# Narrow expert items: the first two row blocks of w_up in fp32r products too, weight pieces in slots by a table

## The diff under test

Row blocks 0 and 1 of w_up are split like the others, so each item has twelve pieces in place of ten: eight of w_up and four of w_down. The buffer of a piece is taken from the table `SLOT`, and a rounding waits until both the products and the subtraction of the piece that was there before are done. The bias products come first. Row blocks 0 to 5 are now multiplied over all four banks before the next; row blocks 6 and 7 over banks 2 and 0 and then 3 and 1, each followed by the rest products of blocks 4 to 7 bank by bank. The transposes of the first half of the hidden rows come after all of w_up's products, not ahead of the last bank's rest products. Buffer 0 is released after its rest products. The diff, without the hunks that only rename or count semaphores:

```diff
@@ -60,6 +60,11 @@
 NFULL = 7
 NOBODY = 8192.0
 ROW = D + NE
+NATIVE = 0
+U_PIECES = KT - NATIVE
+AHEAD = 2
+PIECES = U_PIECES + 4
+SLOT = (0, 2, 1, 3, 0, 4, 1, 2, 0, 3, 1, 4)
 
 
 class Map:
...
@@ -138,6 +143,18 @@
             if c < 4:
                 return w_up[0, bass.ds(e, 1), 2 * P * c:2 * P * (c + 1), :].rearrange("e (k p) n -> p (e k) n", p=P)
             return w_down[0, bass.ds(e, 1), 4 * P * (c - 4):4 * P * (c - 3), :].rearrange("e (k p) n -> p (e k) n", p=P)
+
+        def piece_of(buffers, j):
+
+            if j < U_PIECES:
+                k = j + NATIVE
+                return k // 2, rows_of(buffers[k // 2], 2)[:, k % 2, :]
+            c = 4 + (j - U_PIECES) // 2
+            return c, rows_of(buffers[c], 2)[:, (j - U_PIECES) % 2, :]
+
+        def before_in_slot(j):
+
+            return max(q for q in range(j - PIECES, j) if SLOT[q % PIECES] == SLOT[j])
 
         def rows_of(buffer, k):
 
...
@@ -1456,23 +1471,26 @@
 
                 def round_piece(i, j):
 
-                    act.wait_ge(s_fr, 10 * i + j + 1)
-                    if j < 6:
-                        act.wait_ge(s_raw[1 + j // 2], 16 * i + 16)
-                        src = rows_of(raw[1 + j // 2], 2)[:, j % 2, :]
-                        act.activation(wh[j % 5][:], src, ACT.Copy).then_inc(s_ua, 1)
+                    c, src = piece_of(raw, j)
+                    n = before_in_slot(j)
+                    act.wait_ge(s_fr, PIECES * i + PIECES + n + 1)
+                    if n % PIECES < U_PIECES:
+                        act.wait_ge(s_ub, U_PIECES * (i + n // PIECES + 1) + n % PIECES + 1)
                     else:
-                        d = 4 + (j - 6) // 2
-                        act.wait_ge(s_raw[d], 16 * i + 16)
-                        src = rows_of(raw[d], 2)[:, j % 2, :]
-                        act.activation(wh[j % 5][:], src, ACT.Copy).then_inc(s_wa, 2)
+                        act.wait_ge(s_wb, 8 * (i + n // PIECES + 1) + 2 * (n % PIECES - U_PIECES + 1))
+                    act.wait_ge(s_raw[c], 16 * i + 16)
+                    ins = act.activation(wh[SLOT[j]][:], src, ACT.Copy)
+                    if j < U_PIECES:
+                        ins.then_inc(s_ua, 1)
+                    else:
+                        ins.then_inc(s_wa, 2)
 
                 def x_narrow(i):
                     act.wait_ge(s_xt, 4 * i + 2)
-                    act.activation(xw[:], psum[4][:, 0:2 * P].rearrange("p (k t) -> p k t", k=2), ACT.Copy).then_inc(s_xe[0], 1)
-                    act.activation(xh[:, 0:2, :], psum[4][:, 2 * P:].rearrange("p (k t) -> p k t", k=2), ACT.Copy).then_inc(s_xh, 1)
+                    act.activation(xh[:, 0:4 - NATIVE, :], psum[4][:, NATIVE * P:].rearrange("p (k t) -> p k t", k=4 - NATIVE),
+                                   ACT.Copy).then_inc(s_xe[0], 1)
                     act.wait_ge(s_xt, 4 * i + 4)
-                    act.activation(xh[:, 2:, :], psum[5][:].rearrange("p (k t) -> p k t", k=4), ACT.Copy).then_inc(s_xe[0], 1)
+                    act.activation(xh[:, 4 - NATIVE:, :], psum[5][:].rearrange("p (k t) -> p k t", k=4), ACT.Copy).then_inc(s_xe[0], 1)
 
                 def select_up(i):
                     e = act.value_load(tab[0:1, bass.ds(i, 1)], min_val=0, max_val=NE - 1)
...
@@ -1508,23 +1526,23 @@
                         last.then_inc(s_eva, 1)
 
                 def narrow(i, blocks):
-                    for j in range(2, 7):
+                    for j in range(AHEAD, U_PIECES + 1):
                         round_piece(i, j)
                     act.wait_ge(s_pd, i * NCH + 2)
                     select_down(i)
                     if blocks == 1:
                         select_up(i + 1)
+                    round_piece(i, U_PIECES + 1)
                     sigmoid_rows(i, 0)
+                    round_piece(i, U_PIECES + 2)
+                    sigmoid_rows(i, 1)
                     hidden_round(i, 0)
-                    sigmoid_rows(i, 1)
-                    round_piece(i, 7)
-                    round_piece(i, 8)
+                    round_piece(i, U_PIECES + 3)
                     hidden_round(i, 1)
-                    round_piece(i, 9)
                     if blocks == 1:
                         x_narrow(i + 1)
-                        round_piece(i + 1, 0)
-                        round_piece(i + 1, 1)
+                        for j in range(AHEAD):
+                            round_piece(i + 1, j)
                     y_narrow(i)
                     if blocks == 2:
                         x_evac(act, i + 1, 0, blocks)
...
@@ -1784,23 +1804,21 @@
                     dve.tensor_copy(gn[:, 0:1], rows[0][:, bass.ds(e + D, 1)]).then_inc(s_gn, 2)
 
                 def x_rest(i):
-                    dve.wait_ge(s_xh, i + 1)
-                    dve.tensor_tensor(xl[:, 0:2, :], psum[4][:, 2 * P:].rearrange("p (k t) -> p k t", k=2),
-                                      xh[:, 0:2, :].bitcast(F32), ALU.subtract).then_inc(s_xe[1], 1)
+                    dve.wait_ge(s_xe[0], 2 * i + 1)
+                    dve.tensor_tensor(xl[:, 0:4 - NATIVE, :], psum[4][:, NATIVE * P:].rearrange("p (k t) -> p k t", k=4 - NATIVE),
+                                      xh[:, 0:4 - NATIVE, :].bitcast(F32), ALU.subtract).then_inc(s_xe[1], 1)
                     dve.wait_ge(s_xe[0], 2 * i + 2)
-                    dve.tensor_tensor(xl[:, 2:, :], psum[5][:].rearrange("p (k t) -> p k t", k=4),
-                                      xh[:, 2:, :].bitcast(F32), ALU.subtract).then_inc(s_xe[1], 1)
+                    dve.tensor_tensor(xl[:, 4 - NATIVE:, :], psum[5][:].rearrange("p (k t) -> p k t", k=4),
+                                      xh[:, 4 - NATIVE:, :].bitcast(F32), ALU.subtract).then_inc(s_xe[1], 1)
 
                 def piece_rest(i, j):
 
-                    c = 1 + j // 2
-                    if j < 6:
-                        dve.wait_ge(s_ua, 6 * i + j + 1)
+                    if j < U_PIECES:
+                        dve.wait_ge(s_ua, U_PIECES * i + j + 1)
                     else:
-                        dve.wait_ge(s_wa, 8 * i + 2 * (j - 5))
-                    rest = rows_of(raw_r[c], 2)[:, j % 2, :]
-                    ins = dve.tensor_tensor(rest, rows_of(raw[c], 2)[:, j % 2, :], wh[j % 5][:].bitcast(F32), ALU.subtract)
-                    if j < 6:
+                        dve.wait_ge(s_wa, 8 * i + 2 * (j - U_PIECES + 1))
+                    ins = dve.tensor_tensor(piece_of(raw_r, j)[1], piece_of(raw, j)[1], wh[SLOT[j]][:].bitcast(F32), ALU.subtract)
+                    if j < U_PIECES:
                         ins.then_inc(s_ub, 1)
                     else:
                         ins.then_inc(s_wb, 2)
...
@@ -1831,8 +1849,8 @@
                     piece_rest(i, 2)
                     piece_rest(i, 3)
                     index(i + 1, blocks)
-                    piece_rest(i, 4)
-                    piece_rest(i, 5)
+                    for j in range(4, U_PIECES):
+                        piece_rest(i, j)
                     dve.wait_ge(s_sd, i + 1)
                     dve.wait_ge(s_ye, 4 * i + 1)
                     dve.wait_ge(s_eva, 2 * i + 2)
...
@@ -1840,16 +1858,16 @@
                     dve.wait_ge(s_pc, 3 * i + 5)
                     dve.tensor_copy(ixc[:], ixm[:])
                     dve.tensor_copy(gc[:], gn[:]).then_inc(s_cur, 1)
+                    piece_rest(i, U_PIECES)
                     lin_rows(i, 0)
-                    piece_rest(i, 6)
                     hidden_rows(i, 0)
+                    piece_rest(i, U_PIECES + 1)
                     hidden_t_rest(i, 0)
                     lin_rows(i, 1)
                     hidden_rows(i, 1)
-                    piece_rest(i, 7)
+                    piece_rest(i, U_PIECES + 2)
                     hidden_t_rest(i, 1)
-                    piece_rest(i, 8)
-                    piece_rest(i, 9)
+                    piece_rest(i, U_PIECES + 3)
                     if blocks == 1:
                         gate_in(i + 1)
                         x_rest(i + 1)
...
@@ -2109,57 +2127,66 @@
                     def n_of(bank):
                         return slice(bank * 512, bank * 512 + 512)
 
-                    def up(bank, x, w, stop=False):
-                        return pe.matmul(psum[bank][:], x, w, start=False, stop=stop)
-
-                    pe.wait_ge(s_raw[0], 16 * i + 16)
+                    def up(bank, x, w, start=False, stop=False):
+                        return pe.matmul(psum[bank][:], x, w, start=start, stop=stop)
+
+                    def bias(bank):
+                        up(bank, selu[:], tb_r[:, n_of(bank)], start=True)
+
+                    def up_rounded(k, *banks):
+                        j = k - NATIVE
+                        pe.wait_ge(s_ua, U_PIECES * i + j + 1)
+                        for x in (xh, xl):
+                            for bank in banks:
+                                last = up(bank, x[:, j, :], wh[SLOT[j]][:, n_of(bank)])
```

(109 more changed lines are left out.)

## The program it belongs to

```python
def clamped_swiglu(a):
    x_glu, x_lin = a[..., :D_EXPERT], a[..., D_EXPERT:]
    x_glu = jnp.minimum(x_glu, SWIGLU_LIMIT)
    x_lin = jnp.clip(x_lin, -SWIGLU_LIMIT, SWIGLU_LIMIT)
    return x_glu * jax.nn.sigmoid(SWIGLU_ALPHA * x_glu) * (x_lin + 1.0)
...
    # xb: up to 128 tokens of one expert e; w_up[e] is 1024 x 2048, w_down[e] is 1024 x 1024
    def expert_block(args):
        xb, e = args
        a = xb @ w_up[e] + b_up[e]
        return clamped_swiglu(a) @ w_down[e] + b_down[e]
```

## Baseline

| what | value |
|---|---|
| median of 3 runs | 1960.67 us (1960.4 to 1967.45) |
| the profiled execution | 1962.46 us, span 1960.8 us |
| TensorE (PE) busy over the span | 1892.6 us, 97% |
| VectorE (DVE) busy | 1105.6 us, 56% |
| ScalarE (ACT) busy | 820.4 us, 42% |
| float32 products of narrow items (L2121) | 256 instructions, 16 in an item |
| one rounding of a w_up piece on ScalarE (L1463) | 1,927 ns mean |
| mean granted clock of TensorE | 0.982 of full speed |

### Profiler output for the unedited kernel

How to read it: one execution, slowest core, us unless ns; L and a number is a source line. 1 busy time by engine, 2 the same in 40 slices (tenths; PEclk the granted TensorE clock), 3 DMA queues, 4 the chain that set the end, 5 groups by cost and what they waited for, 6 DMA issues and landing times.

```text
span 1960.8 us, 33078 instructions
## 1 busy us (share of the span) xinstructions
PE 1892.6 (97%) x11894; PEld 1565.6 (80%) x11894; DVE 1105.6 (56%) x1717; ACT 820.4 (42%) x1156; POOL 246.9 (13%) x212
## 2 busy tenths in 40 slices
PE   8999999999599999999999999999999999999995
PEld 6777788888377777777777798888888998988884
DVE  5343367523678877887887744444444444444446
ACT  4312345422556655665665532222233222222234
POOL 0000000000121221122122111111111111111100
PEclk9999989999699999999999999999999999999998
DMA  5223844232799998999999897787778877777773
GB/s 194 71 86 130 265 104 101 55 116 100 283 381 355 362 358 335 369 355 355 350 368 354 333 341 282 279 279 279 279 279 280 281 267 260 275 265 258 265 262 145
DMA packets 176238, 507.71 MB, mean 259 GB/s; under 512 B 13704, under 2 KB 14344, under 8 KB 159746
## 3 DMA queue, kind: packets, MB, share of 16 engines
q1 hardware_dynamic: 159074, 457.65, 63.6%
q0 software_dynamic: 16000, 47.31, 8.4%
q10 hardware_dynamic: 1120, 2.16, 0.3%
HBM read 469.29 MB, written 46.33 MB: 263 GB/s over the span
## 4 chain that ended last, share of the span: by engine, by line
PE 76%; DVE 2%; DMA 1%; issue 1%; ACT 0%; DVEq 0%; POOL 0%; SPq 0%; ACTq 0%; POOLq 0%
PE ps L2055 26%; PE ps L2113 14%; PE ps L2193 6%; PE ps L2121 5%; PE ps L2200 3%; PE ps L2091 3%; PE ps L2098 3%; PE ps L2065 3%; PE ps L2092 3%; PE ps L2037 2%; PE ps L1948 1%; PE ps L1950 1%; PE ps L1949 1%; PE ps L2104 1%; PE ps L2167 1%
## 5 line engine op out<-in xcount | busy, mean ns | idle before, releaser
L2055 PE MATMUL ps<-xg,weights 128*128 128x136 f32 (+2 forms) x4096 | 511.4, 287 | 2.5 <-DVE xg L1217 0.8
L2055 PEld LDWEIGHTS ps<-xg,weights 128*128 128x128 f32 x4096 | 505.1, 190 | 9.0 <-issue 9.0
L1802 DVE TENSOR_TENSOR weights_r<-weights,w_rounded 128x2048 fp32r<-128x2048 f32 x160 | 361.7, 2286 | 8.4 <-ACT w_rounded L1463 7.1
L1341 POOL DMA_INDIRECT acc_d<-y_rows,row_index_now x62 | 139.1, 2244 | 837.6 <-ACT y_rows L1451 438.6
L1463 ACT ACTIVATE w_rounded<-weights 128x2048 fp32r<-128x2048 f32 x96 | 178.8, 1927 | 55.0 <-PE ps L2113 55.0
L1748 DVE TENSOR_TENSOR weights_r<-weights,w_down_rounded 128x1024 fp32r<-128x1024 f32 x128 | 148.1, 1219 | 28.5 <-PE ps L2069 28.5
L1762 DVE TENSOR_SCALAR glu<-ps,b_up_t 128x136 f32<-128x136 f32 (+2 forms) x128 | 38.3, 361 | 177.9 <-PE ps L2055 177.9
L2113 PE MATMUL ps<-w_rounded,x_rounded 128*128 128x512 f32 x384 | 136.5, 396 | 0.0
L2113 PE MATMUL ps<-w_rounded,x_rest 128*128 128x512 f32 x384 | 134.8, 392 | 0.0
L1423 ACT ACTIVATE w_down_rounded<-weights 128x1024 fp32r<-128x1024 f32 x128 | 124.2, 1041 | 0.0
L1468 ACT ACTIVATE w_rounded<-weights 128x2048 fp32r<-128x2048 f32 x64 | 120.7, 1911 | 0.0
(11 more groups left out here) (317 smaller groups left out, 3175.9 us busy)
## 6 DMA issues: line engine op xcount, KB each, us to landing
weights<-in_w_up SPq DMA_DIRECT2D x128, 2048.0 KB, 10.3
weights<-in_w_down SPq DMA_DIRECT2D x64, 2048.0 KB, 11.4
weights<-in_w_in SPq DMA_DIRECT2D x3, 2048.0 KB, 8.4
xt<-in_x SPq DMA_DIRECT2D x8, 512.0 KB, 4.0
qk_d<-stage_rounded SPq DMA_DIRECT2D x16, 256.0 KB, 2.4
qk_d<-stage_rest SPq DMA_DIRECT2D x16, 256.0 KB, 3.0
q_stack<-qk_d SPq DMA_DIRECT2D x16, 256.0 KB
k_stack<-qk_d SPq DMA_DIRECT2D x16, 256.0 KB
```

The source lines that it names most:

```text
L1341: pool.indirect_dma_start(out=acc_d, out_offset=bass.IndirectOffsetOnAxis(ap=ixc[0:BLK[b], b:b + 1], axis=0), in_=yr[b][0:BLK[b], :], in_o ...
L1802: ins = dve.tensor_tensor(rest, rows_of(raw[c], 2)[:, j % 2, :], wh[j % 5][:].bitcast(F32), ALU.subtract)
L2055: last = pe.matmul(o, raw[c][:, k, t * P:(t + 1) * P], xg[:, k, 0:w], start=(k == 0), stop=(k == KT - 1))
```

## Forecast, written ahead of the run

TensorE was taken to bound the narrow items, busy 40.00 of 40.00 us. From 1960.7 us, less 20 for cheaper products, plus 3 for waits, it forecast about 1944 us, range 1936 to 1957.

## Timing with the edit

Faster: a run takes 0.74% less time than it did.

The changed kernel takes 1944.13 us (median of 4 runs, 1942.87 to 1946.7) against 1960.54 us before (median of 4, 1957.67 to 1967.45). The ratio is 0.9926, 95% interval 0.9907 to 0.9944: faster by 0.56 to 0.93%. The ratio isn't the quotient of the two medians, which is 0.9916 (16.4 us less); both lie in the interval.

The account below looks back on a forecast made before the run.

Parts of the forecast that it names:

- The product term: Front of each narrow item, w_up row blocks 0 and 1: 28 products take 6.55 us for 7.81, 1.26 us less.
- VectorE doesn't become the bound: Narrow items: VectorE's work rises from 30.9 to 35.5 us an item, still under the new item time of 36.9 us.
- The allowance of 0.2 us an item for waits of TensorE: Narrow items: TensorE waits briefly for VectorE's late subtractions of w_up and hidden rows, 0.2 us an item, 3 us in all.
- the count of items: L2121 ran 256 instructions, 16 an item, so 16 narrow items each gain: 20 us at most.
- The other side, VectorE late by 2 us in each item: TensorE waits 2 us an item at two places, 0.7 us lost an item, 1972 us; slower by over 0.5%: 0.09.
- DMA: Narrow items: the bytes stay, and 35.5 us of transfers an item still fit in 36.9 us.

## Looking back

### Why the prediction was right, and which of its terms were not

The forecast was 1944 us, the measurement 1944.13, a ratio of 0.9926 (0.9907 to 0.9944). The direction and the mechanism were right. That it agrees to 0.1 us is luck: the forecast was 17 us less and the narrow items' stretch gained 13.8, while the medians differ by 16.4, as the unchanged stages ahead vary by some microseconds from one execution to the next. And two of its terms were off, one each way: the saving of one item was forecast too small, and the first item was counted as a gain.

- **Main cause.** A narrow item was bound by TensorE (40.00 of 40.00 us busy), and eight float32 products of 512 columns took 0.86 us each ((7.79 us less 0.92 us for four bias products at 0.23 us)/8) where the three fp32r products put in place of each take 0.69. With the float32 products put back and the new order kept, an item took 38.29 us; with the fp32r products 37.05; before the change 38.19. The whole gain is this arithmetic, and the new order gives none of it: by itself it cost 0.10 us. The Trainium skill, "FP8 and Floating Point Precision", section "TensorE Precision Notes", has true float32 as "4 passes through PE array"; an estimate by that rule, with one pass for an fp32r product, is a quarter less for three of them. The trace agrees roughly, with 20% less (0.69 against 0.86 us).
- **The product term, 1.26 us an item, was 1.36.** It was worked out from eight products that multiply by a rest, at 0.234 us each; the 28 products at the front of the item took 6.45 us, 0.230 each.
- **"VectorE doesn't become the bound" was right.** It was forecast at 35.5 us of work an item; it has 35.1 (455.46/480 x 37.05). With the two added subtractions left out and TensorE's work kept the item was no shorter (37.04 us). With one more pass of 2.29 us it was 37.64 us, TensorE waited for a subtraction in each item, and VectorE set it. The Trainium skill's "VectorE: DVE Perf Modes", section "The TRN2 errata — SBUF-src ops pay a fixed extra latency per instruction", gives (N+151)/0.96 ns for a float32 tensor_tensor add, 2291 ns at 2048 elements; the trace agrees for this subtraction, with 2285.
- **The allowance of 0.2 us an item for waits of TensorE was the right size by luck, for the wrong engine.** The prediction blamed late subtractions of VectorE. An item gave back 0.22 us net: it lost 0.36 us ahead of the first product of w_down and was 0.14 us shorter elsewhere. At that place TensorE waits for ScalarE to round the first half's transposed hidden rows, and the change put this rounding behind the second half's sigmoid, which can start only after w_up's last product; before, it stood ahead of it. The change also moved the transposes behind those products, so that only 1.23 us of other work of TensorE are left there. With the two instructions of ScalarE swapped back the item took 36.84 us in place of 37.05, so their order is 0.21 of the 0.36 us, and the other 0.14 is the latency of transposes and rounding. Moving the transposes back alone made the item longer, 37.49 us, since the sigmoid still stood ahead.
- **The step that failed is the count of items.** The prediction took the saving times 16. Fifteen items gained 1.14 us each, 17.1 us in all, but the first got 3.4 us longer (45.81 against 42.44 us). The bias products now come first there and need an operand that ScalarE prepared after x had come, and TensorE stayed at the lower clock for longer. With that operand prepared earlier the first item took 42.98 us; some 0.7 us of this difference is chance, by when the clock rose. So the stretch of narrow items gained 13.8 us and not 17.
- **The other side, VectorE late by 2 us in each item**, did not come about; the changed kernel's profile has 0.0 us of idle time of TensorE ahead of the 512 products of w_up's rests.
- **DMA.** Its share went from 0.93 to 0.96 in stretches of 40 us, for the same bytes in less time. In the items after the first the profile shows no wait of TensorE for a transfer.

### What to carry to other kernels

Where TensorE is full, splitting a float32 product into three fp32r ones was worth 0.17 us per product of 512 columns, if the engines that make the parts have room: here one more rounding and one more subtraction of 128x2048 served four products, and VectorE had 1.7 us an item left at the end. Where an instruction is moved to the front of an item, look at the first item apart, since there the operand prepared "one item ahead" isn't there yet. And a gap on the full engine is closed by following the instruction it waits for back through that instruction's own engine: moving the transposes that feed it ahead did not help (the item went from 37.05 to 37.49 us), while putting it ahead of one other instruction of ScalarE did (36.84 us).

### What the runs showed of the hardware that was not expected

A group of matmuls that follows float32 products seems slow in the timeline though it isn't: four bias products took 1.34 us from start to start behind them and 0.92 us elsewhere, while the sum with the float32 products was the same either way (7.81 and 7.79 us). Rates of mixed forms should be read over the whole run of them.

Before the narrow items TensorE has been idle for 11 us and stands at a granted clock of 0.50 (1.2 GHz). Short waits behind it cost more than themselves. The kernel before, which ran on without a gap from its x transposes at 520.63 us, had a mean clock of 0.97 between 525 and 530 us, so it was at full speed about 4.7 us after they began. The changed kernel, with waits of 2.40 and 0.58 us, was only after 12.5 us, and four other kernels with the same two waits were after 10.8 to 11.4 us; with waits of 0.65 and 0.64 us it was 8.4 us. This accounts for the first item, as an estimate: it has 2.98 us of waits in place of 1.02 us before, and of the 7.8 us by which the clock rose later 4.8 are work at half speed, 2.4 us lost. Less the 1.1 us that the other items gained, that is 3.2 us, and 3.4 were measured. Each of these times is from one trace.
